# The last up matrices in halves, and the per-layer input turned inside the last down product

### What does this kernel compute?

```python
def expert_block(args):                       # 32 experts, each token goes to 2
    xblk, e = args
    h = jax.nn.silu(xblk @ w_gate_e[e]) * (xblk @ w_up_e[e])
    return h @ w_down_e[e]
...
h = h + moe_out.reshape(bsz, s, d)
u = rms_norm(h, norm_ple_g[l])
ple_gate = jax.nn.sigmoid((u @ w_ple_gate[l]).astype(jnp.float32)).astype(h.dtype)
h = h + ple_gate * (p[l] @ w_ple[l])          # p: 512 x 256, w_ple: 256 x 1024
return rms_norm(h, final_norm_g)
```

### What does the change do?

- The loads of the two up matrices of the last pair go in halves: first halves of both, then second halves. The product starts when the two first halves are there and waits for the second ones at half of its depth.
- The load of p moves ahead of the last quarters of the last down matrices. Its transposes run inside the last down product, between its second and third steps of four. Their copies out of PSUM come before the last pair's scaled rows.
- w_ple comes in two column halves with a semaphore each. The eight tiles of p @ w_ple go by column half (four row tiles of the left half first); seven of them, not six, stand ahead of the first transposes of the residual. Two copies of these tiles go ahead of the first `gate_high`.
- On VectorE one of the four pieces of the first `gate_low` stands ahead of the first `add_y`, two behind it, and the fourth behind the first `split_h2`; all four stood ahead of it.
- One semaphore is merged into another in the setup.

```diff
@@ loads, on the sync engine
-                for n in range(LEAD + 4, 3 * NE - 4):
+                for n in range(LEAD + 4, 3 * NE - 6):
                     wait_expert_read(n - LEAD)
                     load_expert(n)
+                for n in (3 * NE - 6, 3 * NE - 5):
+                    wait_expert_read(n - LEAD)
+                    load_part(n, 0, 2, last_part[3])
+                for n in (3 * NE - 6, 3 * NE - 5):
+                    load_part(n, 2, 4, slot_full[n % LEAD])
...
                 for n in (3 * NE - 2, 3 * NE - 1):
                     wait_expert_read(n - LEAD)
                     load_part(n, 0, 2, last_part[1])
+                wait_expert_read(max(range(6, 3 * NE, LEAD)))
+                sp.dma_start(p_rows, p[0, 0].rearrange("(i p) n -> p i n", p=P)).then_inc(p_in, 16)
                 for n in (3 * NE - 2, 3 * NE - 1):
                     load_part(n, 2, 3, last_part[2])
...
-                    wait_expert_read(max(range(6, 3 * NE, LEAD)))
-                    sp.dma_start(p_rows, p[0, 0].rearrange("(i p) n -> p i n", p=P)).then_inc(p_in, 16)
-                    sp.dma_start(wple, w_ple[0].rearrange("(k p) n -> p k n", p=P)).then_inc(wple_in, 16)
+                    for h in range(2):
+                        half = slice(h * HALF, (h + 1) * HALF)
+                        sp.dma_start(wple[:, :, half], w_ple[0].rearrange("(k p) n -> p k n", p=P)[:, :, half]).then_inc(wple_in[h], 16)
@@ ScalarE
+                act.wait_ge(pT_psum, r + 1)
+                nc.scalar.activation(pT[:, 0, :], bank[6][:, :], ACT.Copy).then_inc(pT_ready, 1)
                 scale_y(n0, PAIRS - 1)
...
-            act.wait_ge(pT_psum, 1)
-            nc.scalar.activation(pT[:, 0, :], bank[6][:, :], ACT.Copy).then_inc(pT0_ready, 1)
-            gate_high(0)
...
+            copy_ple(0)
+            copy_ple(1)
+            gate_high(0)
+            copy_ple(2)
+            copy_ple(3)
             after(nc.scalar.activation(std[:, 2 * TT:2 * TT + 1], eps[:, :], ACT.Sqrt))
-            for q in range(4):
+            for q in range(4, 2 * TT - 1):
                 copy_ple(q)
             copy_h2T(0)
-            copy_ple(4)
             gate_high(1)
-            for q in range(5, 2 * TT):
-                copy_ple(q)
+            copy_ple(2 * TT - 1)
             copy_h2T(1)
@@ VectorE
                 restore(n0, TT - 1)
+                dve.wait_ge(pT_psum, r + 1)
+                v.tensor_copy(pT[:, 1, :], bank[7][:, :]).then_inc(pT_ready, 1)
                 scale_y(n0, PAIRS - 1)
-
-            dve.wait_ge(pT_psum, 1)
-            v.tensor_copy(pT[:, 1, :], bank[7][:, :]).then_inc(pT1_ready, 1)
...
-            gate_low(dve, 0)
+            gate_low(dve, 0, 0, 1)
             add_y(0)
+            gate_low(dve, 0, 1, 3)
             split_h2(0)
+            gate_low(dve, 0, 3, 4)
             add_y(1)
             gate_low(dve, 1)
@@ TensorE, gate_or_up
-                for e in experts:
-                    wait_landed(r, load_of[which, e])
+                halved = (which, m) == (1, PAIRS - 1)
+                if halved:
+                    pe.wait_ge(last_part[3], r * 32 + 32)
+                else:
+                    for e in experts:
+                        wait_landed(r, load_of[which, e])
...
                 for k in range(KD):
+                    if halved and k == KD // 2:
+                        for e in experts:
+                            wait_landed(r, load_of[which, e])
@@ TensorE, down
+            def transpose_p(r):
+                pe.wait_ge(p_in, r * 16 + 16)
+                for i in range(TT):
+                    for k in range(KP):
+                        ins = nc.tensor.transpose(bank[6 + k][:, i * P:(i + 1) * P], p_rows[:, i, k * P:(k + 1) * P], ident[:, :])
+                ins.then_inc(pT_psum, 1)
...
                 for k in range(KF):
+                    if (m, k) == (PAIRS - 1, 2):
+                        transpose_p(r)
                     if k in pieces:
@@ TensorE, the end
-            pe.wait_ge(p_in, 16)
-            for i in range(TT):
-                for k in range(KP):
-                    ins = nc.tensor.transpose(bank[6 + k][:, i * P:(i + 1) * P], p_rows[:, i, k * P:(k + 1) * P], ident[:, :])
-            ins.then_inc(pT_psum, 1)
...
             def ple_product(q):
-                i, h = q // 2, q % 2
+                i, h = q % TT, q // TT
+                if i == 0:
+                    pe.wait_ge(wple_in[h], 16)
...
-            pe.wait_ge(pT0_ready, 1)
-            pe.wait_ge(pT1_ready, 1)
-            pe.wait_ge(wple_in, 16)
-            for q in range(6):
+            pe.wait_ge(pT_ready, rounds * 2 + 2)
+            for q in range(2 * TT - 1):
                 ple_product(q)
             transpose_h2(0)
-            ple_product(6)
-            ple_product(7)
+            ple_product(2 * TT - 1)
```

More of the change, by code:

```diff
@@ L271, in build @@
         gain_in = sem("gain_in")
-        last_part = [sem(f"last_part{p}") for p in range(3)]
+        last_part = [sem(f"last_part{p}") for p in range(4)]
         part_used = sem("part_used")
@@ L276, in build @@
         p_in = sem("p_in")
-        wple_in = sem("wple_in")
+        wple_in = [sem(f"wple_in{h}") for h in range(2)]
         const_ready = sem("const_ready")
         pool_step = sem("pool_step")
-        zero_ready = sem("zero_ready")
         vec_psum = sem("vec_psum")
@@ L371, in build @@
         pT_psum = sem("pT_psum")
-        pT1_ready = sem("pT1_ready")
-        pT0_ready = sem("pT0_ready")
+        pT_ready = sem("pT_ready")
         ple_psum = sem("ple_psum")
@@ L424, in build, with gate_low @@
         gate_steps = [(h, slice(k, k + KD // 2)) for h in range(2) for k in (0, KD // 2)]
-        def gate_low(dve, step):
+        def gate_low(dve, step, first=0, last=KD // 2):
             h, ks = gate_steps[step]
             dve.wait_ge(pg_high_ready, step + 1)
-            for k in range(ks.start, ks.stop):
+            for k in range(ks.start + first, ks.start + last):
                 ins = nc.vector.scalar_tensor_tensor(out=gate_part("low", h)[:, k, :], in0=gate_part("whole", h)[:, k, :],
@@ L433, in gate_low @@
                                                      op0=ALU.mult, op1=ALU.subtract)
-            ins.then_inc(pg_low_ready, 1)
+            if last == KD // 2:
+                ins.then_inc(pg_low_ready, 1)
         def rows_split(eng, api, i):
@@ L528, in small_loads @@
                     row += v.shape[0]
-                sp.wait_ge(zero_ready, 1)
+                sp.wait_ge(const_ready, 4)
                 for w, src in enumerate((w_rg, w_ig)):
@@ L620, in _ @@
                             sp.wait_ge(h1_restored, r * TT + TT)
+                        if n == 6:
+                            sp.wait_ge(pT_ready, r * 2 + 4)
                         if n in LEFT_LAST:
@@ L670, in _ @@
                                     pattern=[[-1, P]], channel_multiplier=1).then_inc(const_ready, 1)
-            nc.gpsimd.memset(diag[:, :, :, :], 0.0).then_inc(zero_ready, 1)
+            nc.gpsimd.memset(diag[:, :, :, :], 0.0).then_inc(const_ready, 1)
             nc.gpsimd.affine_select(out=before[:, :], in_=before[:, :], compare_op=ALU.is_gt, fill=0.0, base=0,
@@ L679, in _ @@
             nc.gpsimd.memset(row_base[:, :], float(FAR)).then_inc(const_ready, 1)
-            pool.wait_ge(const_ready, 8)
+            pool.wait_ge(const_ready, 9)
             nc.gpsimd.memset(xbp[:, :, 0:PAD], 0.0).then_inc(pool_step, 1)
@@ L1007, in copy_ple @@
                 act.wait_ge(ple_psum, q + 1)
-                nc.scalar.activation(ple[:, q // 2, (q % 2) * HALF:(q % 2 + 1) * HALF], ple_bank(q)[:, :],
+                nc.scalar.activation(ple[:, q % TT, q // TT * HALF:(q // TT + 1) * HALF], ple_bank(q)[:, :],
                                      ACT.Copy).then_inc(ple_ready, 1)
-            act.wait_ge(pT_psum, 1)
-            nc.scalar.activation(pT[:, 0, :], bank[6][:, :], ACT.Copy).then_inc(pT0_ready, 1)
-            gate_high(0)
             def norm_h2(i):
@@ L1116, in _ @@
             dve.sem_inc(y_stored, 2)
+            dve.sem_inc(pT_ready, 2)
             for h in range(2):
@@ L1126, in _ @@
                 uT_split(q)
-            dve.wait_ge(const_ready, 8)
+            dve.wait_ge(const_ready, 9)
             dve.wait_ge(vec_psum, 3)
@@ L1775, in gather_next @@
                 gather()
-            pe.wait_ge(const_ready, 8)
+            pe.wait_ge(const_ready, 9)
             transpose_h1(TT - 2)
@@ L1789, in _ @@
                 pe.wait_ge(y_stored, n0 * 2 + 2)
+                pe.wait_ge(pT_ready, r * 2 + 2)
                 pe.wait_ge(pick_ready, r * (TEAMS + 1) + 1)
```

### What did one profiled run look like?

The page is one execution under the profiler, slowest core; times in us unless marked ns, Lnnn a source line. Parts: engine busy times, 40 slices in busy tenths (PEclk is TensorE's granted clock), DMA queues, the critical chain, the costliest instruction groups (busy, mean ns, idle before and its releaser), DMA issues.

```text
span 880.1 us, 10387 instructions
## 1 busy us (share of the span) xinstructions
PE 834.1 (95%) x4297; PEld 523.1 (59%) x4297; DVE 340.0 (39%) x484; ACT 270.5 (31%) x393; POOL 91.4 (10%) x68
## 2 busy tenths in 40 slices
PE   7999999999999999999999999989899797789996
PEld 5888888788888888536535354353353353333686
DVE  7899449962652615411020120101101202005765
ACT  7666347733332236202020200101001001000777
POOL 3436370000000003000000000000000000001000
PEclk9999999999999999999999999999899999999998
DMA  8222222211525766799999999999999999999902
GB/s 241 102 85 96 96 95 96 96 49 49 190 96 203 293 269 265 289 426 425 398 425 432 426 427 428 425 428 430 428 428 426 428 426 429 428 421 363 355 5 95
DMA packets 45192, 253.33 MB, mean 288 GB/s; under 512 B 8853, under 2 KB 9945, under 8 KB 31834
## 3 DMA queue, kind: packets, MB, share of 16 engines
q1 hardware_dynamic: 42696, 248.21, 69.5%
q0 software_dynamic: 2304, 4.20, 1.2%
q10 hardware_dynamic: 146, 0.27, 0.1%
HBM read 246.37 MB, written 10.49 MB: 292 GB/s over the span
## 4 chain that ended last, share of the span: by engine, by line
PE 70%; DMA 17%; SPq 5%; DVE 4%; ACT 3%; issue 2%; DVEq 0%; ACTq 0%
PE bank L1507 68%; DMA ring<-in_w_down_e_dram 14%; DMA ring<-in_w_ple_gate_dram 2%; SPq L519 1%; SPq L630 1%; DVE ring L1178 1%; DVE ring L1158 1%; PE bank L1761 1%; SPq L532 1%; DMA ring<-in_w_in_dram 1%; ACT ring_rounded L414 0%; PE bank L1864 0%; SPq L527 0%; PE bank L1580 0%; ACT ring L799 0%
## 5 line engine op out<-in xcount | busy, mean ns | idle before, releaser
L1507 PE MATMUL bank<-ring_rounded,ring_rounded 128*128 128x512 f32 (+1 forms) x696 | 244.4, 389 | 0.2 <-DVE ring_rounded L1169 0.2
L1507 PE MATMUL bank<-r_rounded,ring_rounded 128*128 128x512 f32 (+1 forms) x744 | 234.4, 389 | 0.4 <-DVE ring_rounded L1113 0.4
L1507 PEld LDWEIGHTS bank<-r_rounded,ring_rounded 128*128 128x128 f32 x744 | 138.9, 188 | 30.2 <-DVE ring_rounded L1113 0.6
L1507 PEld LDWEIGHTS bank<-ring_rounded,ring_rounded 128*128 128x128 f32 x696 | 130.5, 188 | 27.8 <-issue 0.7
L1507 PE MATMUL bank<-ring,gain 128*64 128x512 f32 x472 | 119.7, 612 | 17.4 <-issue 16.1
L1507 PE MATMUL bank<-ring,hT 128*64 128x512 f32 x400 | 111.0, 617 | 6.3 <-DMA ring<-in_w_down_e_dram 6.3
L1507 PE MATMUL bank<-ring,junk 128*64 128x512 f32 x472 | 115.5, 592 | 0.0
L1507 PEld LDWEIGHTS bank<-ring,gain 128*64 128x64 f32 x472 | 36.8, 140 | 84.2 <-issue 81.7
L974 ACT ACTIVATE r<-bank,factor 128x512 f32<-128x512 f32 x16 | 11.0, 687 | 233.0 <-PE bank L1507 233.0
L1507 PEld LDWEIGHTS bank<-ring,junk 128*64 128x64 f32 x472 | 37.9, 137 | 70.9 <-issue 70.8
L1386 DVE TENSOR_SCALAR r<-bank,factor 128x512 f32<-128x512 f32 x16 | 12.0, 751 | 154.6 <-PE bank L1507 154.6
(11 more groups left out here) (239 smaller groups left out, 775.1 us busy)
## 6 DMA issues: line engine op xcount, KB each, us to landing
ring<-in_w_up_e_dram SPq DMA_DIRECT2D x29, 2048.0 KB, 29.6
ring<-in_w_gate_e_dram SPq DMA_DIRECT2D x24, 2048.0 KB, 27.8
ring<-in_w_down_e_dram SPq DMA_DIRECT2D x22, 2048.0 KB, 31.4
ring<-in_w_in_dram SPq DMA_DIRECT2D x18, 1024.0 KB, 7.3
r<-in_w_gate_e_dram SPq DMA_DIRECT2D x5, 2048.0 KB, 25.7
r<-in_w_down_e_dram SPq DMA_DIRECT2D x4, 2048.0 KB, 33.6
ring<-in_w_down_e_dram SPq DMA_DIRECT2D x7, 1024.0 KB, 29.8
ring<-in_w_up_e_dram SPq DMA_DIRECT2D x6, 1024.0 KB, 10.8
```

Of the source, the lines that this page charges most:

```text
L1507: return nc.tensor.matmul(*a, **k)
```

### How long did it take before?

| what | value |
|---|---|
| time, median of 3 runs | 882.74 us (882.72 to 883.56) |
| time of the profiled execution | 881.89 us |
| its span | 880.1 us |
| PE busy | 834.1 us (95%) |
| DVE, ACT busy | 340.0 us (39%), 270.5 us (31%) |
| mean granted clock of TensorE | 0.988 |
| data read from HBM, written | 246.37 MB, 10.49 MB |
| chain that ended last | PE 70%, DMA 17% of the span |

### What happened to the run time?

The kernel needs nearly the same time, 0.17% more.

The changed kernel takes 884.08 us (median of 21 runs, 883.14 to 885.18); the kernel before, run beside it, 882.72 us (21 runs, 881.49 to 883.68). The ratio is 1.0017 (95% interval 1.0011 to 1.0024): slower by 1.36 us. The profiled execution took 883.14 us with a span of 881.4 us, 1.3 us more than the span before.

The account below looks back on a forecast made before the run. Bound by the weight stream at 423 GB/s up to the last down product, then by nearly continuous TensorE. Gate products come 1.4 us sooner, waiting for returned rows leaves some 0.2 us: 882.5 us, between 881.1 and 883.5.

Parts of the forecast that it names:

- a gain of some 0.2 us: Whole kernel: of 1.4 us gained ahead of the gate products, some 0.2 us remain after the wait for returned rows.
- VectorE's work in that stretch was unchanged: Around the additions of returned rows: VectorE's work stays the same and paces the next blocks alike.
- the landing of the returned rows would set the second addition: Behind the last down product: rows land some 0.4 us later; two additions of 1.23 us end near 828.1.
- the second transposes came near 828.2: TensorE, transposes of the second block of returned rows: start near 828.2, after 828.40 before.
- the first product of p was to move from 811.52 to about 810.1: First tile of p @ w_ple: earlier without transposes of p and without 1.06 us of waiting for w_ple.
- The last quarters of the weights were to land near 807.9: End of the weight stream: 8.39 MB of down matrices at 423 GB/s, with p's 1.2 us ahead.
- the down product ended at 810.6 and not 809.7: Last down product: its last step, a quarter of 7.04 us, ends near 809.7, after 809.4 before.
- The last up product did start about 2 us earlier: Last up product: halves start it 1.9 us sooner, which goes into stream waits and transposes of p, 1.09 us.
- The scatter of the last pair did move back: Scatter behind the last down product: some 0.4 us later, and the landing of returned rows hangs on it.
- the landing of the second returned rows limits the gain: After eight products TensorE needs the second returned rows; of 1.4 us some 0.2 us remain.
- The prediction's rival: Ahead of the last up product: 1.88 us not the landing; transposes lengthen the down product by 1.1 us; 883.3 us.

### Why was the prediction wrong?

The prediction was no change, 882.5 us with a range up to 883.5; measured was 884.08 us for 882.72, slower by 0.17%. That this is still within 0.2%, to which the prediction gave 0.79, does not speak for its path: a gain of some 0.2 us was worked out, and a loss of 1.36 us came.

**The main cause.** The changed order puts a seventh product of p and w_ple, and its copy on ScalarE, ahead of the first transposes of the residual. They hold up the split of these rows on VectorE and, through its order, the addition of the second returned rows behind it; TensorE comes to the second transposes and idles for 0.95 us, and what follows them takes 51.7 to 51.9 us in the traces of all eight kernels. With that product and its copy alone moved back behind the transposes the idle time was gone, the ratio to the kernel before fell from 1.0017 (1.0011 to 1.0024) to 1.0001 (0.9992 to 1.0010), and the time from the first product to the second transposes from 17.81 to 16.54 us (16.88 before the change). Put alone into the kernel before, the same product ahead raised that time to 17.49 us and the median by 0.73 us, with an interval of the ratio (0.9999 to 1.0017) that just reaches 1.

By the traces the 0.93 us that this stretch grew are a sum of three: 0.61 for the seventh product by itself, 0.65 for VectorE's new order, in which a piece of `gate_low` stands between split and addition (with the old order the changed kernel took 17.16 us there), and 0.34 taken off, since the fifth product no longer waits for a copy. The piece costs TensorE no idle time as long as only six products stand ahead, so the seventh is what both depend on. The times do not show the share of VectorE's order: with VectorE's old order the ratio was 1.0014 (1.0005 to 1.0023).

**The step that failed first: the forecast that VectorE's work in that stretch was unchanged, and that the landing of the returned rows would set the second addition, so that the second transposes came near 828.2.** They came at 829.55. The total work was unchanged, its order was not. The prediction moved the first tile to an earlier time but did not follow the seventh product through the copy, the split and the last piece of `gate_low` to the addition, which started at 827.01, after VectorE's own work and not after a landing.

**The second: the first product of p was to move from 811.52 to about 810.1; it started at 811.74.** Two terms were wrong. The last quarters of the weights were to land near 807.9, by 423 GB/s for the whole stream; the last stretch ran at 383 GB/s, the last step started at 808.68, and the down product ended at 810.6 and not 809.7 (the landing moves by over 2 us between executions, so one trace does not settle this term). And a wait was left out: the products stand behind the scaling of the last pair's rows (0.75 us, 1.12 us of idle time with the waiting on both sides, and 1.12 to 1.13 us in each of the four traces with this order). Before the change the transposes of p and the landing of w_ple covered it; once they were moved away it came to the surface. With the wait moved behind the products the ratio was 1.0004 (0.9995 to 1.0013); with the seventh product moved back as well 0.9998, which undoes the loss but gains nothing that is clear of the noise.

**What held.** The last up product did start about 2 us earlier (784.64 for 786.80), and as forecast it brought nothing: the time went into waits of 1.31 and 0.41 us for the down matrices, whose bytes come no sooner. With the up matrices loaded whole the kernel was no slower (ratio 1.0012). The scatter of the last pair did move back, from 811.03 to 812.20. The forecast was that the landing of the second returned rows limits the gain; a limit by returned rows shows on TensorE only with six products ahead and no wait for the scaled rows, and there it is the first rows, with a wait of 0.51 us on VectorE and 0.28 us on TensorE. The prediction's rival was that the 1.88 us of idle time ahead of the last up product were not the landing of its matrix, so that the time would be 883.3 us. It was nearer the measured time, but for another reason: the idle time was gone with the halves and came back, 1.87 us, with whole matrices.

**A reading that misleads.** PE's busy time rose from 834.1 to 836.3 us with the same 4297 instructions. The Trainium skill, "Trainium Kernel Development and Optimization", section Performance Expectations, warns that matmul busy time is a bad metric for how close a kernel is to roofline, because matmuls are pipelined. No run here measures that distance. What the traces show is that busy time does not measure the work either: over all eight kernels it lies between 833.9 and 837.1 us at 4297 instructions, and the lowest belongs to the changed kernel with whole up matrices, whose median was 0.78 us above that of the kernel before. The idle times with their releasers told the story.

### What carries over to other kernels?

When products are moved ahead of a step that feeds another engine, follow the first result of that step through each engine's program order until it comes back to the bound engine; the same work in another order can cost an idle time there. When work is moved away from a place, look for the waits that it covered, here 1.12 us for rows that the next products do not read. Behind a stream that is bound by its bytes, splitting a load only moved a wait here. Where such a stream lands at another time in each execution, traces are best compared from event to event, not by their absolute times.

### What did the runs show of the hardware?

The DMA engines moved 423 GB/s (before) and 419 GB/s (changed) between 786.8 and 794.8 us, but 387 GB/s (before, 801.7 to 808.0) and 383 GB/s (changed, 801.7 to 808.7) near the end of the stream, while their busy share stayed between 0.98 and 1.02. A scatter of scaled rows falls into that stretch, but what takes the rate down was not tried and stays open.

The landing of the same weights moved by over 2 us between profiled executions of kernels that load them alike: the last down product, which waited for them in each, started between 801.73 and 804.01 us in the five kernels with the halves.

The granted clock of TensorE between 801.7 and 808.0 us was 1.00 in seven of the eight traces and 0.73 in the eighth, where the engine had idled for 2.46 us just before; between 804 and 808 us it was 0.56 to 0.59 there, near the lower of its two levels (1.2 of 2.4 GHz). The 16 products behind that idle time took 5.35 us, in place of 3.65. In the other traces the idle time at that place was at most 1.85 us.
